# Key attention by both groups in one unit, with three linear layers as its filling

## The diff under test

The key attention goes by 8 units (query tile, branch) of all 8 heads, in the order of tiles 3, 0, 2, 1, where a long and a short tile alternate. The score matmuls of the two groups are issued one behind the other into two banks; they use the upper and the lower 64 rows of the array. The value matmuls of both groups write the upper and lower 64 partitions of one bank. Of the copies of transposed probabilities ACT makes group 0's and DVE group 1's. The pieces are now those of `mg`, `proj gla` and `mn`, 192 of them; their number between two steps is PIECES. The halves of the GLA output take four of the eight slots of the weight ring meanwhile. The merge phase keeps `proj nsa` alone, and the first two tiles of `out` start with six of their eight blocks before either takes the last two.

```diff
-PIECES = [(2, 1, 1), (2, 1, 1), (2, 1, 0), (2, 1, 0)]
+PIECES = (2, 4, 3, 2)
...
-KEY_UNITS = [(i, b, g) for i in range(TT) for b in range(2) for g in range(NG)]
+KEY_UNITS = [(3, 0), (0, 0), (3, 1), (0, 1), (2, 0), (1, 0), (2, 1), (1, 1)]
...
+    def merge_pieces(self):
         for f in range(KD):
+            self.og_split(f)
+            yield from self.piece_tile("merge gates", self.mg_out, f, "h")
+            self.open_gate = "mg", f
+        for f in range(KD):
+            yield from self.piece_tile("proj gla", self.pg_out, f, "og")
...
+            yield from self.piece_tile("merge gates", self.mn_out, f, "h")
+            self.open_gate = "mn", f
...
+        def values(u, scores):
+            i, b = KEY_UNITS[u]
             self.key_turn(u, 0)
             next(scores, None)
-            fill(fills[1])
+            fill(PIECES[2])
             for kb in range(i + 1):
                 if kb < i:
                     self.key_turn(u, kb + 1)
                 if kb:
-                    fill(fills[2])
+                    fill(PIECES[3])
                 self.key_value(u, kb)
                 next(scores, None)
...
+        def scores(u):
             for j in range(REP):
+                self.key_score(u, j)
+                if j:
+                    self.key_prob(u, j - 1)
                 yield
+            self.key_prob(u, REP - 1)
+        for u, (i, b) in enumerate(KEY_UNITS):
+            if u:
+                self.key_weigh(u - 1)
+            if b == 0:
+                self.cmp_score(i)
+                fill(PIECES[0])
+                self.cmp_softmax(i)
+            here = scores(u)
+            next(here)
+            fill(PIECES[0])
+            next(here)
+            fill(PIECES[1])
+            if u:
+                values(u - 1, here)
+            if b == 0:
+                self.cmp_turn(i)
+                next(here, None)
+                fill(PIECES[2])
+                self.cmp_value(i)
+            finish(here)
...
     def merge_phase(self):
         self.wide_linear()
-        for f in range(KD):
-            self.og_split(f)
-        for j in range(0, KD, 2):
-            finish(self.by_column("merge gates", self.mn_out, 2, f0=j))
...
-            finish(self.by_column("proj gla", self.pg_out, 2, src="og", f0=j))
-            finish(self.by_column("proj nsa", self.pn_out, 2, src="on", nk=4, f0=j))
...
+        for f, _ in enumerate(self.by_column("proj nsa", self.pn_out, KD, src="on", nk=4)):
+            self.mixed_split(f, free_at)
...
     # TensorE
     def key_score(self, u, j):
...
+        banks = [self.take("score", ("score", u, j, g), ("key_max", NH * u + NG * j + g + 1)) for g in range(NG)]
         self.wait_ge("lin_act", self.by_act("nk_out", b))
...
+        for g in range(NG):
+            rows = slice(DH * g, DH * g + DH)
+            self.nc.tensor.matmul(banks[g][:, 0:P * (i + 1)], k.nsa_q[rows, j, P * i:P * i + P],
+                                  k.nsa_k[rows, b, 0:P * (i + 1)], start=True, stop=True).then_inc(k.sem["key_raw"], 1)
...
     def key_value(self, u, kb):
...
+        for g in range(NG):
+            vs = slice(P * b + DH * g, P * b + DH * g + DH)
+            self.nc.tensor.matmul(o[DH * g:DH * g + DH, :], k.nsa_v[:, kb, vs], k.turned_at[g][at % 2], start=False,
+                                  stop=(b == 1 and kb == i), skip_group_check=True).then_inc(k.sem["pv_done"], 1)
...
     # DVE, new; ACT copies group 0 in the same way
+    def key_turn(self, u, kb):
+        k = self.k
+        at = KEY_BEFORE[u] + kb
+        self.wait_ge("p_turned", NG * at + 2)
+        if at > 1:
+            self.wait_ge("pv_done", NG * (at - 1))
+        self.nc.vector.tensor_copy(k.turned_at[1][at % 2], self.bank("turned", at, 1)[:, :]).then_inc(k.sem["pt_dve"], 1)
```

More of the change, by code:

```diff
@@ L355, with probs_of, mixed_count @@
 SB_TOTAL = sum(SB_WIDTHS)
-KEY_UNITS = [(i, b, g) for i in range(TT) for b in range(2) for g in range(NG)]
+KEY_UNITS = [(3, 0), (0, 0), (3, 1), (0, 1), (2, 0), (1, 0), (2, 1), (1, 1)]
 KEY_BEFORE = [sum(KEY_UNITS[v][0] + 1 for v in range(u)) for u in range(len(KEY_UNITS) + 1)]
-def unit_of(i, b, g):
-    return (i * 2 + b) * NG + g
+QUERY_TILES = [3, 0, 2, 1]
+PROBS_AT = {3: 0, 0: NH * S, 2: 0, 1: NH * 3 * P}
+def probs_of(k, u, head):
+    width = P * (KEY_UNITS[u][0] + 1)
+    at = PROBS_AT[KEY_UNITS[u][0]] + head * width
+    return k.probs[:, at:at + width]
+MIXED_BY_POOL = (0, 2, 4)
+def mixed_count(f):
+    return sum((m in MIXED_BY_POOL) == (f in MIXED_BY_POOL) for m in range(f + 1))
 def rstd_index(stage, i, which=1):
@@ L389, in __init__ @@
         self.freed, self.h_from, self.last_up = {}, ("norm", 0), None
[L390 removed]
+        self.cat_order, self.guests, self.open_gate = [], set(), None
     def wait_ge(self, name, value):
@@ L479, in by_row @@
             self.t += 1
[L480 to L487, removed]
+            tile = t, (evacuate.__name__, *tag, n, i), held[n], i, nk, src
+            first.append((n, i, tile))
+            if len(first) <= begun:
+                self.row_tile(*tile, range(nk - 2))
+                if len(first) < begun:
+                    continue
+                for _, _, each in first:
+                    self.row_tile(*each, range(nk - 2, nk))
+            else:
+                self.row_tile(*tile, range(nk))
+                first = [first[-1]]
+                begun = 0
+            for n, i, (t, *_) in first:
+                if i not in late:
+                    evacuate(*tag, n, i, t)
+                if i == TT - 1:
+                    for c in held[n]:
+                        self.freed[c] = t
+                self.bring(PACE)
+                yield
+            first = []
     def turn_behind(self, stage, i, t):
@@ L608, in compression_phase, with piece_tile @@
         finish(late)
-    def gate_pieces(self):
-        for f in range(KD):
[L614 to L630, removed]
+    def piece_tile(self, layer, evacuate, f, src):
+        n, t = self.next_chunk(layer), self.t
+        self.t += 1
+        for j in range(KD):
+            self.column_piece(t, (evacuate.__name__, f), n, j, src)
+            if j == 1 and self.open_gate:
+                self.gate_log(*self.open_gate)
+            if j == 3 and self.open_gate:
+                self.gate_inverse(*self.open_gate)
+                self.open_gate = None
+            if j in (2, 5):
+                self.bring(1)
+            if j == KD - 1:
+                evacuate(f, t)
+                self.freed[n] = t
+            yield
+    def merge_pieces(self):
+        for f in range(KD):
+            self.og_split(f)
[3 more added lines that the diff above has]
+            yield from self.piece_tile("proj gla", self.pg_out, f, "og")
+            if f == KD - 1:
+                self.freed["og"] = self.t - 1
+            yield from self.piece_tile("merge gates", self.mn_out, f, "h")
+            self.open_gate = "mn", f
+        self.gate_log(*self.open_gate)
+        self.gate_inverse(*self.open_gate)
     def nsa_phase(self):
         self.nsa_begin()
-        pieces = self.gate_pieces()
+        pieces = self.merge_pieces()
         def fill(n):
@@ L657, in values @@
                 if kb:
-                    fill(fills[2])
+                    fill(PIECES[3])
                 self.key_value(u, kb)
                 next(scores, None)
-            if (b, g) == (1, 1):
+            if b == 1:
                 self.nsa_out(i)
-        def scores(i, b, g):
+        def scores(u):
             for j in range(REP):
-                self.key_score(unit_of(i, b, g), j)
-                self.key_prob(unit_of(i, b, g), j)
+                self.key_score(u, j)
+                if j:
+                    self.key_prob(u, j - 1)
                 yield
[L670 to L689, removed]
+            self.key_prob(u, REP - 1)
[19 more added lines that the diff above has]
+            finish(here)
+        self.key_weigh(len(KEY_UNITS) - 1)
+        fill(PIECES[1])
+        values(len(KEY_UNITS) - 1, iter(()))
         finish(pieces)
@@ L931, with place_chunks @@
 REGULAR = [n for n in range(len(CHUNKS)) if n not in GUESTS]
-SLOT = {n: r % NW for r, n in enumerate(REGULAR)}
-BEFORE = {n: REGULAR[r - NW] for r, n in enumerate(REGULAR) if r >= NW}
+SLOT, BEFORE, OG_SLOTS = {}, {}, []
+def place_chunks():
+    turns, owner = list(range(NW)), {}
+    last_q = max(n for n in REGULAR if CHUNKS[n][0] == "nsa q")
+    last_og = max(n for n in REGULAR if CHUNKS[n][0] == "proj gla")
+    for n in REGULAR:
+        s = next(s for s in turns if s not in OG_SLOTS or n > last_og)
+        turns.remove(s)
+        turns.append(s)
+        if s in owner:
+            BEFORE[n] = owner[s]
+        owner[s] = n
+        if n == last_q:
+            OG_SLOTS.extend(SLOT.get(m, s) for m in range(n - REP + 1, n + 1))
+        if n == last_og:
+            owner.update({s: "og" for s in OG_SLOTS})
+        SLOT[n] = s
+place_chunks()
```

(95 more changed lines are left out.)

233 lines of the change are left out of this document (114 added, 119 removed).

## The computation

```python
# for each group g, head r, block of queries (t = query, pos = key)
s_c = qb @ kc.T - slopes * dist_c;  p_c = masked_softmax(s_c, end_c <= t);  o_c = p_c @ vc
s_s = qb @ ks.T - slopes * dist_s;  p_s = masked_softmax(s_s, pos_s <= t);  o_s = p_s @ vs
s_w = qb @ kw.T - slopes * dist_w;  p_w = masked_softmax(s_w, mask_w);      o_w = p_w @ vw
o_nsa = gb[..., 0:1] * o_c + gb[..., 1:2] * o_s + gb[..., 2:3] * o_w
...
mixed = (jax.nn.sigmoid(merge_gla) * (o_gla @ w_proj_gla)
         + jax.nn.sigmoid(merge_nsa) * (o_nsa @ w_proj_nsa))
x = x + rms_norm(mixed @ w_out, norm_mix_post)
```

## The kernel as it stood

| | us |
|---|---|
| time, median of 3 runs | 1670.85 (1667.19 to 1672.58) |
| the profiled execution: its own time | 1673.61 |
| its span | 1671.4 |
| TensorE busy | 1601.0 (96%) |
| DVE busy | 715.5 (43%) |
| ACT busy | 633.6 (38%) |
| GpSimd busy | 139.1 (8%) |
| mean granted TensorE clock | 0.975 |

### Its profile

The page is one execution under the profiler, slowest core; times in us unless marked ns, Lnnn a source line. Parts: engine busy times, 40 slices in busy tenths (PEclk is TensorE's granted clock), DMA queues, the critical chain, the costliest instruction groups (busy, mean ns, idle before and its releaser), DMA issues.

```text
span 1671.4 us, 17881 instructions
## 1 busy us (share of the span) xinstructions
PE 1601.0 (96%) x7262; PEld 1244.1 (74%) x7262; DVE 715.5 (43%) x1183; ACT 633.6 (38%) x1160; POOL 139.1 (8%) x74
## 2 busy tenths in 40 slices
PE   6999989988899999999999999889999999999998
PEld 5877768644447888888888887767667888888886
DVE  4344432334434355432323335487754543344343
ACT  6433321354454335422122225544463532232232
POOL 0101111000002020101010101010000010100100
PEclk9999997999999999999999999999999999999999
DMA  5231221100002332322231322131111322323221
GB/s 200 94 113 64 89 97 54 38 26 25 13 13 89 101 132 95 126 88 92 72 125 64 122 85 78 46 125 50 39 39 51 111 92 76 102 88 101 82 82 51
DMA packets 38225, 135.01 MB, mean 81 GB/s; under 512 B 4848, under 2 KB 5232, under 8 KB 37888
## 3 DMA queue, kind: packets, MB, share of 16 engines
q1 hardware_dynamic: 38144, 133.88, 24.2%
HBM read 131.76 MB, written 2.10 MB: 80 GB/s over the span
## 4 chain that ended last, share of the span: by engine, by line
PE 91%; DVE 5%; ACT 3%; issue 1%; DMA 0%; DVEq 0%; SPq 0%; ACTq 0%
PE bank L1125 14%; PE bank L1126 14%; PE bank L1127 14%; PE bank L1176 9%; PE bank L1175 9%; PE bank L1174 9%; PE bank L1338 3%; PE bank L1357 2%; PE bank L1409 1%; PE bank L1144 1%; PE bank L1145 1%; PE bank L1146 1%; PE bank L1348 1%; PE bank L1396 1%; PE bank L1427 1%; PE bank L1279 1%
## 5 line engine op out<-in xcount | busy, mean ns | idle before, releaser
L1125 PE MATMUL bank<-h_hi,w_hi 128*128 128x512 f32 x912 | 367.9, 403 | 0.0
L1126 PE MATMUL bank<-h_hi,w_lo 128*128 128x512 f32 x912 | 364.3, 399 | 0.0
L1127 PE MATMUL bank<-h_lo,w_hi 128*128 128x512 f32 x912 | 363.7, 399 | 0.0
L1437 ACT ACTIVATE w_hi<-w_raw 128x1024 fp32r<-128x1024 f32 (+2 forms) x227 | 229.9, 1034 | 294.6 <-PE bank L1176 204.5
L1865 DVE TENSOR_TENSOR w_lo<-w_raw,w_hi 128x1024 fp32r<-128x1024 f32 (+1 forms) x182 | 227.5, 1261 | 227.9 <-ACT w_hi L1437 227.8
L2344 POOL TENSOR_TENSOR w_lo<-w_raw,w_hi 128x1024 fp32r<-128x1024 f32 (+2 forms) x45 | 107.8, 2395 | 1233.6 <-ACT w_hi L1437 1233.6
L1125 PEld LDWEIGHTS bank<-h_hi,w_hi 128*128 128x128 f32 x912 | 174.1, 191 | 45.0 <-issue 2.9
L1127 PEld LDWEIGHTS bank<-h_lo,w_hi 128*128 128x128 f32 x912 | 173.7, 190 | 42.3
L1126 PEld LDWEIGHTS bank<-h_hi,w_lo 128*128 128x128 f32 x912 | 174.0, 191 | 40.9 <-issue 0.2
L1176 PE MATMUL bank<-w_lo,f_hi 128*128 128x512 f32 x432 | 170.5, 395 | 0.0
L1175 PE MATMUL bank<-w_hi,f_lo 128*128 128x512 f32 x432 | 169.5, 392 | 0.0
(11 more groups left out here) (248 smaller groups left out, 2075.9 us busy)
## 6 DMA issues: line engine op xcount, KB each, us to landing
w_raw<-in_wstream SPq DMA_DIRECT2D x224, 512.0 KB, 3.3
x<-in_x SPq DMA_DIRECT2D x4, 512.0 KB, 6.9
w_k<-in_w_k SPq DMA_DIRECT2D x1, 2048.0 KB, 8.2
w_v<-in_w_v SPq DMA_DIRECT2D x1, 2048.0 KB, 8.8
x<-in_x SPq DMA_DIRECT2D x1, 2048.0 KB, 8.3
w_raw<-in_wstream SPq DMA_DIRECT2D x8, 256.0 KB, 3.0
out<-acc SPq DMA_DIRECT2D x8, 256.0 KB, 2.0
w_raw<-in_wstream SPq DMA_DIRECT2D x2, 444.0 KB, 4.3
```

What stands on the lines that cost most here:

```text
L1125: self.nc.tensor.matmul(o, hi[:, j, cols], in_hi[:, j, :], start=(j == 0), stop=False)
L1126: self.nc.tensor.matmul(o, lo[:, j, cols], in_hi[:, j, :], start=False, stop=False)
L1127: done = self.nc.tensor.matmul(o, hi[:, j, cols], in_lo[:, j, :], start=False, stop=(j == nk - 1))
L1437: return self.nc.scalar.activation(out, in_, function, **how)
```

## Expected

The prediction took TensorE, busy for 96% of the span, to bound the kernel. Its terms, 14 + 17 + 7 + 13 + 3 - 7 = 47 us saved, gave 1624 us, range 1606 to 1646.

## On the chip

The edit saved 3.8% of the run time.

The changed kernel took 1607.65 us in the median of four runs (1603.64 to 1611.38), the kernel before 1671.71 us beside it. The ratio is 0.962, with a 95% interval of 0.9587 to 0.9653: 63.5 us less.

A forecast was written before the change was run, and what follows sets the result against it.

The forecast's parts named there:

- Scores in two row halves, 14 us for the keys: Key attention: paired 64-row score matmuls of the two groups run at once, 17 us less about 3 already overlapping, 14 saved.
- Values in two column halves, 17 us, if they overlap: Key attention: 20 pairs of value matmuls save 0.85 us each, 17 us, if column halves overlap, which no row shows.
- Compressed scores and values, 3 and 4 us: Compressed scores (6.6 us) and values (7.8 us) on TensorE: halving them saves 3 and 4 us.
- 13 us of the 19 us idle would be filled: TensorE's 19 us idle, 15.5 before the transposes: with 192 pieces to fill with, 6 left, 13 saved.
- 7 us set against new waits: Loss of 7 us for new waits at the ends of longer units and for DVE's larger share of work.
- 3 us from the clock: TensorE's granted clock, 0.94 from 325 to 500 us in the key attention: regaining clock gives about 3 us.
- The 160 transposes stay: TensorE's 160 transposes: they stay, with no saving counted.
- Linear matmuls stay: All linear matmuls on TensorE: they stay, with no saving counted.
- worst case: Key attention: neither kind of pair overlaps and 8 units wait some 7 us each, 56 less 19 now idle: about 1700 us.

## Review

### Why the prediction came out right, with one cause missing

The main cause of the 63.5 us is that matmuls that use half of TensorE's array now run two at a time. With both groups of heads put into one half again, in key and compressed scores and values and at the same addresses, the kernel took 1648.96 us and lost 39.6 of the 63.5 us (ratio 0.9857 instead of 0.962, known to some 10 us). The second cause is not in the attention at all: the weight arrays moved from 64 bytes beyond a multiple of 128 bytes to a multiple of 128, where the activations lie, and that alone made the kernel before 19.7 us quicker (1649.01 us). Order and filling without the pairs account for the 4 us that are left, with an uncertainty of some 9. Those runs without pairs were also granted a lower clock, 0.967 to 0.980 against 0.973 to 0.980; with span times clock in place of time the three shares are about 31, 22 and 9 us.

Point by point:

- *Scores in two row halves, 14 us for the keys.* Right. A timeline row of before had shown one such overlap by chance, at a change of units: 1.13 us for a pair 512 wide, and 1.13 is what such a pair takes in the changed kernel. With only the key scores put back into one half the kernel lost 17.5 us; a pair 384 wide took 1.52 instead of 0.92 us.
- *Values in two column halves, 17 us, if they overlap.* Right: with only the key values put back into one half it lost 15.7 us. In the trace the second matmul of a pair starts 6 or 7 ns behind the first, and 0.91 us behind it when both use one half. The Trainium skill (TensorE: Matmul & The Clock Gate, Measured speedup vs the span model) gives about 4 ns for each further tile of a pack, in rows and columns alike. That is near what this trace shows, for fp32 matmuls in two records each. Before the run this term was a guess that no row backed, as the prediction said.
- *Compressed scores and values, 3 and 4 us.* Near: 6.6 and 7.8 us of busy time became 4.3 and 4.4, 2.3 and 3.4 less. No run isolated them.
- *13 us of the 19 us idle would be filled, and 7 us set against new waits.* The filling came out, but the term for new waits was too small, by some 10 us; inside the attention this is the step that failed. With the changed order and pieces but no pairs TensorE was idle for 7.9 us inside the attention, 14 less than the 21.8 before. With the pairs it was idle for 17.8: they shorten TensorE's work in front of the same work of DVE, and 8 to 10 us of what they save is waited away again (with only the key scores back in one half 11.8 us were left, with only the key values 15.3; the kernel without pairs also ran longer at the lower clock, which leaves less to wait for). The sum took the pairs at their full worth and had no term that follows from them. Another 8 us of new waits lie behind the attention, in the merge phase. Over the whole stretch the idle time was 21.8 us before and 26.0 after, where the prediction had 6 us less. The filling pays all the same: with about 53 instead of about 114 pieces between the steps the kernel took 1624.73 us, 18.4 us more, of which 6 us was idle time and the larger part the clock.
- *3 us from the clock.* Not shown either way. In the two profiled executions the clock was at its lower level for 27.2 us of this stretch before and for 10.2 after, which is worth up to 8.5 us. But over all executions the whole program was granted 0.976 after (four executions) and 0.975 to 0.980, mostly 0.977 or 0.978, before (fourteen timed beside the experiments): no gain.
- *The 160 transposes stay.* Their number did; their time fell from 27.6 to 21.6 us of busy time. They now come in groups of eight instead of four, and about 3 us of it is that, the rest the clock of the two executions.
- *Linear matmuls stay.* Wrong, and this is the largest step that failed: a term of 17 to 20 us put at nothing. Their number stays, their step fell from 231.5 to 227.2 ns by the new addresses. The prediction read the diff for its order of work and passed over the lines that place arrays.

One of these waits, in the changed kernel's trace. TensorE's matmuls start in the order of the program, and a pair of scores needs two banks that DVE must first have read. Before DVE comes to that it has the compressed softmax or, as here, six weighings in a row, 2.47 us (start, duration; in brackets TensorE's idle time):

```profile
360.43 2.47 DVE L2310 TENSOR_SCALAR probs<-probs,nsa_stats 128x512 f32<-128x512 f32 x6
...
363.46 0.49 PE L1399 MATMUL bank<-nsa_k,nsa_q 64*128 64x128 f32 x4 [2.21 <-DVE nsa_stats L2291]
```

With the old addresses the changed kernel took 1621.74 us (ratio 0.9722, or 1625 us beside the 1671.71 of before), and 1624 was predicted. That the terms inside the attention add up this closely is in part luck: the idle time came out 10 us worse than the sum had it, and the transposes, the clock and larger pairs made up for it. The 17 to 20 us of the addresses then brought the time to the lower end of the range. The prediction's worst case is also off in its own arithmetic: 56 less 19 us more than before is 1708, not 1700; it didn't come about, since both kinds of pair overlap.

### What to carry to other kernels

Where two independent matmuls each use 64 rows or 64 columns of the array, issue them one behind the other into different halves and different banks or partitions. A pair of values 512 wide took 1.08 instead of 1.93 us, and one chance neighbourhood in the trace of before can show the overlap ahead of the change. Then ask what TensorE will wait for once that work is shorter: here 41 us of work went by the pairs (the four groups with and without them, in the step from each matmul to the next at full clock) and 8 to 10 us came back as waits for DVE. In a kernel bound by TensorE read every line of a diff that moves arrays: a step that changes by 2% in untouched code is seen at once if the same matmul's start-to-start time is compared in both traces. And look at how long the clock stays at its lower level in several executions, not in one: it can cost or give back more than the idle time that a change is about.

### What the runs showed of the hardware

- In the linear matmuls, 512 wide, what costs TensorE some nanoseconds a step is that one operand starts on a multiple of 128 bytes and the other 64 bytes beyond one. With the weights 64 bytes beyond a multiple of 128 and the activations (h_hi, h_lo, og_hi) on one, moving past them, the median step was 233 to 234 ns; with both on a multiple it was 226 to 227; and with both 64 bytes beyond one (on_hi, on_lo, or in the changed kernel with the old addresses the halves of the GLA output in the weight ring) it was 226 to 227 as well. With the weights moving and f_hi or f_lo loaded as the stationary side, the two 64 bytes apart, it was 226, 229 and 232 ns for the three products in turn, and 229 to 231 with h_hi or h_lo stationary. Why the three differ stays open, and so does whether other distances than 64 bytes matter. ACT and DVE, which write the halves, took the same time (1052 and 1278 ns before, 1051 and 1283 after, for 1024 elements). The Trainium skill (SBUF — State Buffer, Operand start alignment) asks only that an fp32 operand start at a multiple of 4 bytes, and says that its runs timed nothing, so nothing there contradicts this. No run moved one array by itself; the reading rests on the steps of different arrays in the same traces.
- Transposes, one record each, cost less in longer groups. From one start to the next the 160 of them took 24.0 us before, in groups of four, of which 4.2 us at the lower clock, and 18.9 after, in groups of eight, at the full one. At full clock that is about 21.9 against 18.9. With fewer pieces between the steps they took 23.0 us, 8.9 of them at the lower clock, which is 18.6 at the full one: that rise was the clock alone. No run changed the groups and nothing else.
- The granted clock differs between executions of one kernel. The changed kernel without pairs took 1634.84 us at 0.980 and 1654.81 at 0.967. The lower level held for 23.9 us ahead of the rearranged stretch in the trace of the changed kernel and for 41.0 in this one, where their work is the same. What decides it no run here shows.
